# Second block: scores and branch products over all 128 rows, with zeros beside the 64 rows of a head

### What does this kernel compute?

```python
idx_scores = jnp.einsum('bqhs,bqh->bqs',
                        jax.nn.relu(jnp.einsum('bqhd,bsd->bqhs', qis, kf)), ws)
...
logits = (jnp.einsum('bqhd,bshd->bhqs', qs, k).astype(jnp.float32) * scale
          + Fq[..., :, None] - F[:, :, None, :])
...
y = (gates[:, :, 0] * (o_a @ w_branch[:WIDTH_A])
     + gates[:, :, 1] * (o_b @ w_branch[WIDTH_A:WIDTH_A + WIDTH_B])
     + gates[:, :, 2] * (o_c @ w_branch[WIDTH_A + WIDTH_B:]))
return y @ w_out
```

### What was edited?

Every product named above is taken over 128 rows. For the scores of the heads there are two tiles of queries, one with the upper 64 rows zero and one with the lower; the keys stay two heads to a tile. For the indexer there are two key tiles. For the ninth tile of heads (one of b, one of c) the products of the branches read two tiles of values, each with 64 rows of zeros. GpSimd and VectorE write the zeros; the copies that fill a tile of two heads of queries become two copies of 64 rows.

```diff
-        self.qT2, self.kT2 = self.h_hi[:, :, T:2 * T], self.h_lo[:, :, T:2 * T]
+        self.qT2, self.kT2 = (self.h_hi[:, :, T:2 * T], self.x[:, :, T:2 * T]), self.h_lo[:, :, T:2 * T]
+        self.kiT = self.kiT, self.gates[:, 3 * KT - 1, :]
...
+        low, high = slice(0, HD), slice(HD, P)
         if name == "ki":
-            return self.kiT
+            return [(low, self.kiT[0][low]), (high, self.kiT[1][high])]
...
+        if name[0] == "q":
+            return [(low, self.qT2[0][low, at, :]), (high, self.qT2[1][high, at, :])]
+        return [(slice(0, P), self.kT2[:, at, :])]
...
-BRANCH_ROWS = (((0, 0, P), (1, 0, P), (2, 0, P)), ((3, 0, P), (4, 0, P), (7, 0, 64)), ((5, 0, P), (6, 0, P), (7, 64, P)))
+BRANCH_TILES = (((0, 0), (1, 0), (2, 0)), ((3, 0), (4, 0), (7, 0)), ((5, 0), (6, 0), (7, T)))
...
-                i = mm(bank[:, 0:T], w[r0:r1, k, part * P:(part + 1) * P], m.mix[r0:r1, k, 0:T], start=n == 0, stop=n == 2)
+                i = mm(bank[:, 0:T], w[:, k, part * P:(part + 1) * P], m.mix[:, k, c0:c0 + T], start=n == 0, stop=n == 2)
...
-        mm(bank[:, 0:nk], m.qiT[p0:p0 + 64, hd // 2, qt * P:(qt + 1) * P], m.kiT[p0:p0 + 64, 0:nk],
+        mm(bank[:, 0:nk], m.qiT[:, hd // 2, qt * P:(qt + 1) * P], m.kiT[hd % 2][:, 0:nk],
...
-        mm(bank[:, 0:nk], m.qT2[p0:p0 + 64, tile, qt * P:(qt + 1) * P], m.kT2[p0:p0 + 64, tile, 0:nk],
+        mm(bank[:, 0:nk], m.qT2[p0 // HD][:, tile, qt * P:(qt + 1) * P], m.kT2[:, tile, 0:nk],
...
+        for rows, place in m.places(name):
+            i = act(place, m.banks.of(*key)[rows, 0:T], ACT.Identity, bias=m.p2("bin", 1, TILE_ORDER.index(name))[rows])
...
+        if layer == DEPTH:
+            q.wait_ge(*at("group", GI["out", 1, KT - 1]))
+            v.memset(m.mix[HD:P, KT - 1, 0:T], 0.0).then_inc(*made.inc())
+            v.memset(m.mix[0:HD, KT - 1, T:2 * T], 0.0).then_inc(*made.inc("zeros"))
...
+        for rows, place in m.places(name):
+            i = tt(place, m.banks.of("tile_rot", layer, name)[rows, 0:T], m.sin1[rows], ALU.mult)
...
+        for rows, place in m.places(name):
+            i = tt(place, place, m.half[4 + n % 4][rows], ALU.add)
...
+    def rel_mask(layer):
+
+        q.wait_ge(*at("group", GI["down", layer - 1, 1, KT - 1, 1]))
+        if layer == DEPTH:
+            nc.gpsimd.memset(m.qT2[0][HD:P], 0.0).then_inc(*zeros.inc())
+            q.wait_ge(*zeros.now())
+            nc.gpsimd.memset(m.qT2[1][0:HD], 0.0).then_inc(*zeros.inc())
+            q.wait_ge(*zeros.now())
+        nc.gpsimd.memset(m.kiT[0][HD:P], 0.0).then_inc(*zeros.inc())
+        q.wait_ge(*zeros.now())
+        nc.gpsimd.memset(m.kiT[1][0:HD], 0.0).then_inc(*zeros.inc("other_halves", layer))
```

More of the change, by code:

```diff
@@ L715, in p2, with places @@
         return self.params[:, C2[name] + off:C2[name] + off + n]
-    def place(self, name):
+    def places(self, name):
+        low, high = slice(0, HD), slice(HD, P)
         if name == "ki":
-            return self.kiT
+            return [(low, self.kiT[0][low]), (high, self.kiT[1][high])]
         if name[:2] == "qi":
-            return self.qiT[:, int(name[2]), :]
+            return [(slice(0, P), self.qiT[:, int(name[2]), :])]
         at = 7 if name[1:] == "bc4" else {"a": 0, "b": 3, "c": 5}[name[1]] + int(name[2])
-        return (self.qT2 if name[0] == "q" else self.kT2)[:, at, :]
+        if name[0] == "q":
+            return [(low, self.qT2[0][low, at, :]), (high, self.qT2[1][high, at, :])]
+        return [(slice(0, P), self.kT2[:, at, :])]
     def raw(self, name, hd):
@@ L938, in branch @@
         q.wait_ge(*at("heads", layer, len(HEADS) - 1))
-        for b, rows in enumerate(BRANCH_ROWS):
+        q.wait_ge(*at("zeros"))
+        for b, tiles in enumerate(BRANCH_TILES):
             bank = bank_for("branch", layer, 2 * c + part, b, small=part)
-            for n, (k, r0, r1) in enumerate(rows):
-                i = mm(bank[:, 0:T], w[r0:r1, k, part * P:(part + 1) * P], m.mix[r0:r1, k, 0:T], start=n == 0, stop=n == 2)
+            for n, (k, c0) in enumerate(tiles):
+                i = mm(bank[:, 0:T], w[:, k, part * P:(part + 1) * P], m.mix[:, k, c0:c0 + T], start=n == 0, stop=n == 2)
             i.then_inc(*products.inc("branch_sums", layer, 2 * c + part, b))
@@ L1082, in idx_scores @@
     def idx_scores(layer, qt, hd):
-        nk, p0 = (qt + 1) * P, 64 * (hd % 2)
+        nk = (qt + 1) * P
+        q.wait_ge(*at("other_halves", layer))
         bank = bank_for("idx_scores", layer, qt, hd)
@@ L1384, in tile_out @@
         q.wait_ge(*at("group", GI[key]))
-        act(m.place(name), m.banks.of(*key)[:, 0:T], ACT.Identity, bias=m.p2("bin", 1, TILE_ORDER.index(name))).then_inc(
-            *made.inc("drained", *key))
+        for rows, place in m.places(name):
+            i = act(place, m.banks.of(*key)[rows, 0:T], ACT.Identity, bias=m.p2("bin", 1, TILE_ORDER.index(name))[rows])
+        i.then_inc(*made.inc("drained", *key))
         prog.events[("tile", layer, name)] = prog.events[("drained", *key)]
@@ L1436, in head_values @@
     def head_values(layer, n):
-        _, _, tile, p0, _ = HEADS[n]
+        name, _, tile, p0, _ = HEADS[n]
+        c0 = T if (name, tile) == ("c", KT - 1) else 0
         q.wait_ge(*at("head_values", layer, n))
-        act(m.mix[p0:p0 + HD, tile, 0:T], m.banks.of("head_values", layer, n)[p0:p0 + HD, 0:T], ACT.Copy).then_inc(
+        if n == 0:
+            q.wait_ge(*at("zeros"))
+        act(m.mix[p0:p0 + HD, tile, c0:c0 + T], m.banks.of("head_values", layer, n)[p0:p0 + HD, 0:T], ACT.Copy).then_inc(
             *made.inc("drained", "head_values", layer, n))
@@ L1445, in gate_logits @@
         q.wait_ge(*at("group", GI[key]))
+        if j == 3 * KT - 1:
+            q.wait_ge(*at("idx_scores", layer, TT - 1, IDX_H - 1))
         act(m.gates[:, j, :], m.banks.of(*key)[:, 0:T], ACT.Identity, bias=m.p2("bgate", 1, j)).then_inc(
@@ L1835, in tile_out @@
         q.wait_ge(*at("tile_rot", layer, name))
-        tt(m.place(name), m.banks.of("tile_rot", layer, name)[:, 0:T], m.sin1, ALU.mult).then_inc(
-            *made.inc("drained", "tile_rot", layer, name))
+        for rows, place in m.places(name):
+            i = tt(place, m.banks.of("tile_rot", layer, name)[rows, 0:T], m.sin1[rows], ALU.mult)
+        i.then_inc(*made.inc("drained", "tile_rot", layer, name))
         q.wait_ge(*at("tile_cos", layer, name))
         own()
-        tt(m.place(name), m.place(name), m.half[4 + n % 4], ALU.add).then_inc(*made.inc("tile", layer, name))
+        for rows, place in m.places(name):
+            i = tt(place, place, m.half[4 + n % 4][rows], ALU.add)
+        i.then_inc(*made.inc("tile", layer, name))
     def values_out(layer, name):
@@ L1960, in gpsimd_program @@
     made = Semaphore(prog, "gpsimd_results")
+    zeros = Semaphore(prog, "zeros_beside_heads")
     rows = Semaphore(prog, "third_row_landed")
@@ L2044, in gpsimd_program @@
     stages = dict(start=start, mod=mod, mods_wide=mods_wide, row_load=row_load, qk_root=qk_root, qk_rot=qk_rot, hid_split=hid_split, tile_raw=tile_raw,
-                  forget_rows=forget_rows)
+                  rel_mask=rel_mask, forget_rows=forget_rows)
     walk(order, stages)
```

### What does the profiler show before the change?

The page is one execution under the profiler, slowest core; times in us unless marked ns, Lnnn a source line. Parts: engine busy times, 40 slices in busy tenths (PEclk is TensorE's granted clock), DMA queues, the critical chain, the costliest instruction groups (busy, mean ns, idle before and its releaser), DMA issues.

```text
span 2131.8 us, 30651 instructions
## 1 busy us (share of the span) xinstructions
PE 1969.1 (92%) x12320; PEld 1729.2 (81%) x12320; DVE 1525.4 (72%) x2732; ACT 911.4 (43%) x1528; POOL 285.8 (13%) x342
## 2 busy tenths in 40 slices
PE   6988778999999899679998999999999999999998
PEld 6775466788888787579998888879999888879998
DVE  6898979978777879788866477475456477566555
ACT  2424532432333244535545446525444446535443
POOL 2110001222222111002200110001210110001210
PEclk9998778999999989789999999999999999999999
DMA  8332224447766634257755332344555342344443
GB/s 345 109 129 79 80 89 178 176 167 273 271 227 234 237 108 150 99 183 267 267 182 187 123 130 99 129 142 170 193 177 179 121 148 100 123 145 158 179 168 129
DMA packets 70493, 354.28 MB, mean 166 GB/s; under 512 B 7504, under 2 KB 11984, under 8 KB 48080
## 3 DMA queue, kind: packets, MB, share of 16 engines
q1 hardware_dynamic: 44864, 259.51, 34.2%
q0 software_dynamic: 25488, 92.81, 12.5%
HBM read 351.24 MB, written 1.05 MB: 165 GB/s over the span
## 4 chain that ended last, share of the span: by engine, by line
PE 72%; DVE 21%; ACT 3%; issue 2%; DMA 1%; SPq 1%; DVEq 0%; ACTq 0%
PE psum L882 19%; PE psum L884 18%; PE psum L883 18%; DVE sb_mod_scratch L1514 6%; PE psum L942 3%; PE psum L926 3%; DVE r_ring L1485 3%; DVE sb_tmp L1615 2%; DVE sb_tmp L1560 1%; PE psum L1096 1%; PE psum L1113 1%; DVE r_h_lo L1550 1%; DVE sb_cols L1717 1%; DMA sb_modring<-w_modT 1%; PE psum L1087 1%
## 5 line engine op out<-in xcount | busy, mean ns | idle before, releaser
L882 PE MATMUL psum<-r_h_hi,sb_hi 128*128 128x256 f32 (+1 forms) x2512 | 788.9, 314 | 12.0 <-DVE r_ring L1485 11.8
L1136 ACT ACTIVATE sb_hi<-sb_ring 128x1024 fp32r<-128x1024 f32 (+3 forms) x490 | 477.8, 977 | 691.4 <-PE psum L884 626.1
L884 PE MATMUL psum<-r_h_hi,r_ring 128*128 128x256 f32 (+1 forms) x2512 | 770.2, 307 | 0.0
L1485 DVE TENSOR_TENSOR r_ring<-sb_ring,sb_hi 128x1024 fp32r<-128x1024 f32 (+3 forms) x490 | 550.5, 1126 | 260.2 <-ACT sb_hi L1136 259.8
L883 PE MATMUL psum<-r_h_lo,sb_hi 128*128 128x256 f32 (+1 forms) x2384 | 726.5, 305 | 0.0
L882 PEld LDWEIGHTS psum<-r_h_hi,sb_hi 128*128 128x128 f32 x2512 | 477.9, 190 | 70.4 <-issue 23.1
L884 PEld LDWEIGHTS psum<-r_h_hi,r_ring 128*128 128x128 f32 x2512 | 477.7, 190 | 24.4
L883 PEld LDWEIGHTS psum<-r_h_lo,sb_hi 128*128 128x128 f32 x2384 | 453.6, 190 | 21.1
L882 PE MATMUL psum<-r_arena,sb_hi 128*128 128x256 f32 (+1 forms) x704 | 217.9, 309 | 0.0
L883 PE MATMUL psum<-r_arena,sb_hi 128*128 128x256 f32 (+1 forms) x704 | 217.9, 309 | 0.0
L884 PE MATMUL psum<-r_arena,r_ring 128*128 128x256 f32 (+1 forms) x704 | 217.8, 309 | 0.0
(11 more groups left out here) (252 smaller groups left out, 2316.3 us busy)
## 6 DMA issues: line engine op xcount, KB each, us to landing
sb_ring<-w_stream SPq DMA_DIRECT2D x174, 1024.0 KB, 4.8
sb_mix<-w_modT POOLq DMA_DIRECT2D x96, 512.0 KB, 4.7
sb_ring<-w_stream SPq DMA_DIRECT2D x64, 704.0 KB, 4.1
sb_modring<-w_modT POOLq DMA_DIRECT2D x80, 512.0 KB, 3.9
sb_arena<-w_mod SPq DMA_DIRECT2D x8, 512.0 KB, 11.5
sb_ring<-w_stream SPq DMA_DIRECT2D x4, 912.0 KB, 4.4
sb_ring<-w_stream SPq DMA_DIRECT2D x6, 512.0 KB, 3.7
sb_ring<-w_stream SPq DMA_DIRECT2D x4, 768.0 KB, 4.2
```

The costliest lines, as they stand in the source:

```text
L882: mm(m.now[:, 0:n], hi[:, k, :], z_hi, start=begin, stop=False)
L884: i = mm(m.now[:, 0:n], lo[:, k, :], z_hi, start=False, stop=end)
L1136: act(m.high(grp), m.weights(grp)[0], ACT.Copy).then_inc(*highs.inc("hi", t))
L1485: tt(rounded, plain, m.high(grp).bitcast(F32), ALU.subtract).then_inc(*lows.inc("lo", t))
```

### How fast was the old version?

| what | value |
|---|---|
| time, median of 3 runs (lowest to highest) | 2135.04 us (2127.92 to 2136.43) |
| the profiled execution: its own time, its span | 2133.36 us, 2131.8 us |
| busy: PE, PEld, DVE, ACT, POOL | 1969.1, 1729.2, 1525.4, 911.4, 285.8 us |
| share of the chain that ended last: PE, DVE, ACT | 72%, 21%, 3% |
| branch products of the third layer: start and length in the chain | 1376.77 us, 37.15 us |
| busy of 50 us from 1310 us: PE, DVE, ACT | 50.00, 34.53, 30.84 us |
| the same from 1360 us | 50.00, 22.41, 18.65 us |
| granted TensorE clock in both stretches | 1.00 |

### What happened to the run time?

The edit saved 1.1% of the run time.

The changed kernel takes 2107.3 us (median of 4 runs, 2105.69 to 2111.84), the kernel before 2134.15 us (4 runs, 2127.92 to 2136.43): a ratio of 0.9888, 95% interval 0.9864 to 0.9913. That is 27 us less by the medians and 24 us (19 to 29) by the ratio.

What follows compares the result with a forecast made beforehand. TensorE was taken to bound the touched stages; removed passages of 12, 12.5 and 18.5 us sum to 43 us, less 4 us for VectorE's low parts leaves 39 us, giving 2096 us, between 2086 and 2110.

Steps and rivals of the forecast that it cites:

- VectorE's free time would absorb most of the added work: Heads' stage: VectorE has 15 us of 50 free, absorbing most of the rotated half tiles' added 4 us a layer.
- the 43 us of passages: Sum of passages between 128-row and 64-row matmuls removed: branch products 12, indexer's scores 12.5, heads' scores 18.5 us.
- The passages around the indexer's scores: Among the large products: two passages, 0.39 us, saved at each of 32 indexer's scores, 12.5 us.
- The passages around the heads' scores: 64 head scores: half, right behind a values product, save one passage, the others two; 18.5 us.
- The passages in the branch products: Branch products: four passages in nine matmuls, 0.77 us, eight times in each of two layers, 12 us in all.
- The half copies absorbed by VectorE, 4 us off for its low parts: Four rotated tiles a layer written as halves, mostly absorbed; 4 us subtracted where VectorE's low parts now end last.
- The way to the other side: VectorE and ScalarE set the shortened beats' pace, zeros and half copies delay each layer's first tiles; gain lost, 2141 us.

### Why was the prediction right and where it was wrong?

The main cause is shown: with the change, TensorE no longer passes between matmuls over 128 rows and matmuls over 64. Each passage costs 0.19 us. From the large product ahead of an indexer's score to the second one behind it, it is 1.06 us with a score over 64 rows and 0.67 with one over 128, and the stretch from the first indexer's score to the last fell by 6.16 us in each of the two layers that the change touches, 12.3 of the 26.2 us that its four stretches lost in all. That it is the passage and not the 64-row product was shown by taking each indexer's score twice in a row in the kernel before: the stretch grew from 44.21 to 49.41 us, the price of the columns alone, where dear products would have made it 55.5. The Trainium skill, page "TensorEngine Tiling (Array Packing)", section "Key Properties", says that changing the tiling mode drains TensorE, while a move to another tile does not; by that rule the price hangs on the change of shape. The traces agree, with 0.19 us a passage; and with the branch products over the lower and the upper 64 rows put side by side in the kernel before, going from one to the other cost no third passage: nine products took 3.86 us, where two passages and the columns of eight products make 3.82.

I forecast 2096 us, 39 us less, in a range of 2086 to 2110; the median became 2107.3, some 27 us less. The ratio, applied to the 2135.04 us that the forecast started from, gives 2111 us (2106 to 2117), just past the range. The direction and the mechanism of the gain were right. What failed is the step that VectorE's free time would absorb most of the added work, with 4 us taken off for all waits: of the 43 us of passages, 26.2 came, so 16.8 were lost and not 4. Point by point:

- *The passages around the indexer's scores, 12.5 us.* Right: 6.16 us twice, 12.3.
- *The passages around the heads' scores, 18.5 us.* Mis-sized by 7.2 us, the largest miss: the stretch lost 5.68 and 5.67 us, 11.3. The passages went as counted, with that behind the 64-column values product staying: the two scores of a head that met no wait were 0.55 us shorter, 0.17 and 0.38. But in the five heads of branch c they gained 0.08 us and not 0.55, 2.3 us a layer, since TensorE's beat was now shorter than the chain of VectorE (scale, mask, maximum) and ScalarE. With VectorE's addition of that mask left out of the changed kernel all five waits of a layer went away; with the added work but the products still over 64 rows none of them arose. Some 1.1 us a layer more were three waits for VectorE at the first heads. VectorE was busy 34.53 us of 50 there, which I read as room; at that share its chain still ended last.
- *The passages in the branch products, 12 us.* Mis-sized by 2.4 us: 4.87 and 4.78, 9.7. Nine products took 3.88 us and not 4.67, as counted, and the stage ran with no break until one new wait of 1.14 to 1.5 us, where VectorE makes the low parts of the next weights ahead of the gating that empties a bank. With the branch products changed alone the stage lost 4.82 and 4.88 us and the wait was there, so it comes with the faster stage itself.
- *The half copies absorbed by VectorE, 4 us off for its low parts.* This step failed where the half copies stand: the stretch behind the indexer's scores grew by 3.55 and 3.56 us, 7.1 in all. Two tiles of queries are rotated just where VectorE also selects tokens, and each costs four instructions where it cost two, 0.42 us apiece, 1.7 us more for both. The low part behind them began at the same time as before, though TensorE came there 2.0 us earlier; TensorE idled 2.57 us (0.9 us between starts before, 2.9 after), and the clock was at its lower level, 1.2 GHz, for some 3 us, which cost 1.5 us more. With the queries of branch a written whole in the changed kernel (its scores are then wrong) the stretch was 15.52 us, not 18.89, and the kernel took 2100.07 us; with all the added work but the products still over 64 rows, the kernel was 0.27% slower than before (0.11 to 0.44%), 6 us, already more than the 4. I had put this work on VectorE's mean room over 50 us and not on the few microseconds where it stands, and I had left out the clock. That a copy of half the rows takes as long as a whole one I had right (0.42 us over 64 partitions and over 128); the Trainium skill, "VectorE: DVE Perf Modes", section "Why `tensor_reduce` can't reduce along partition axis", says that VectorE streams along the free dimension with a pipeline for each partition, and these rows agree.
- *The way to the other side, 2141 us,* where VectorE and ScalarE set the pace of the shortened beats: it came true in part, for the five heads of branch c and for some waits at the first heads.

The rest is small: the norm ahead grew by 0.4 us in each layer, what follows the branch products fell by 0.8 and 1.0 us. The latter did not come back with the branch products changed alone (+0.3 and +0.6 us), and the norm varies by as much in kernels that leave it alone. I take both for the scatter of executions, like the 3.7 us by which this trace was late before the change begins to act; no repeated traces of one kernel show it.

What stays open: the passages around the products of the values, 64 columns wide, were counted as staying, and the trace has them unchanged; taking them away was not tried. Nor was another place in VectorE's order for the half copies, or for the gating in the branch products. And the clock did not fall in every run behind the same idle time: what decides it is open.

### What carries over to other kernels?

Look for small matmuls of another shape among large ones: compare the distance between starts across them with that across a full-shape matmul of as many columns; zeros that make the shape the same can be worth more than the rows that they waste. Two products over different halves of the rows can instead be put side by side, which gave as much here in the branch products (5.03 us a layer against 4.87, each with the same wait for VectorE) without any zeros. And set what the change adds on another engine against that engine's queue in the same few microseconds, not against its mean share.

### What did the runs show of the hardware?

- Two products over the lower and the upper 64 rows, one behind the other in the program and in different banks, ran at once: four weight loads over 64 rows in 0.30 us, where two had taken 0.29, and nine products in 3.86 us and not 4.67. The Trainium skill, "TensorEngine Tiling (Array Packing)", "Key Properties", says that different tiles can load weights and multiply in parallel; this trace agrees.
- A passage shows as idle time of the weight loads put down to "issue": 0.33 us ahead of each load on either side of it, and none in 78 loads in a row once all products had one shape.
- 2.57 us without a matmul were followed by the lower clock level, with starts 0.21 us apart and not 0.12, until 3.7 us after TensorE began again. The length of the idle time did not decide it: with the mask of branch c left out the same 2.57 us stood at the same place in both layers and the granted clock stayed at 1.00; with the added work alone 2.38 us left it full in the third layer, and 2.39 us in the fourth were followed by the lower level.
